# Reordering steps in a four-layer transformer kernel: pair differences, modulation fold, angle table and index scores

### What does this kernel compute?

```python
def _dsa(q, k, v, qi, ki, wi):                      # block 1: sparse attention, one of three mixers
    ...
    def one_block(inp):
        qn, qin, win, n = inp
        tq = n * BLOCK + jnp.arange(BLOCK)
        rel = jax.nn.relu(jnp.einsum('bqhd,bsd->bqhs', qin, ki).astype(jnp.float32))
        score = jnp.einsum('bqh,bqhs->bqs', win.astype(jnp.float32), rel) * idx_scale
        ...
        _, sel = lax.top_k(score, n_sel)            # n_sel = 128
...
def first_block(x, c, ln1, ln2, w_mod, b_mod, w_in, ...):
    c_act = jax.nn.silu(c)
    for l in range(DEPTH):
        mod = c_act @ w_mod[l] + b_mod[l]           # (1024) @ (1024 x 6144)
        sh1, sc1, g1, sh2, sc2, g2 = [m[:, None, :] for m in jnp.split(mod, 6, axis=-1)]
        h = _rms(x, ln1[l]) * (1 + sc1) + sh1
        x = x + g1 * _mixing(h, w_in[l], ...)
        h = _rms(x, ln2[l]) * (1 + sc2) + sh2
        x = x + g2 * _swiglu(h, w_gate[l], w_up[l], w_down[l])
    return x
...
def _rope_tables_2(positions):                      # block 2: positions are an input
    inv_freq = 1.0 / (ROPE_THETA ** (jnp.arange(0, MLA_ROPE, 2, dtype=jnp.float32) / MLA_ROPE))
    ang = positions.astype(jnp.float32)[..., None] * inv_freq
    return jnp.cos(ang), jnp.sin(ang)
```

### What does the change do?

In a feed-forward step the differences of a pair of hidden tiles (`turn`) are put ahead of the modulation piece of the same unit. The product that folds the modulation sums, and what takes it over, come one unit later. The angle table, one step after unit 35 of the last layer of block 1, is made in three steps after units 13, 15 and 17, with its sine on ScalarE after unit 19, and its scratch lies in another buffer. The six index score pairs, which stood together behind tile 5, stand two each inside tiles 5, 6 and 7.

```diff
@@ -307,6 +307,7 @@
+ANGLES_AT = {13: [("angles", 0)], 15: [("angles", 1)], 17: [("angles", 2)], 19: [("sine",)]}
 PIECE_AT1, PIECE_AT2 = tuple(range(1, 12)) + tuple(range(20, 33)), tuple(range(1, 25))
@@ -314,20 +315,20 @@
     for t, u in enumerate(units):
-        if when and t == when[-1] + 2:
+        if when and t == when[-1] + 3:
             o.append(("mb", at))
         o.append(("unit",) + u)
         turn += closes(u)
         if t + 2 < len(units):
             o.append(("S",) + units[t + 2])
+        if u[0] == "gu" and u[2] == wide - 1:
+            o.append(("turn", u[1]))
         if t in when:
             p = when.index(t)
             o += [("ma", 2 * p), ("ma", 2 * p + 1), ("mt", p)]
-        if when and t == when[-1] + 1:
+        if when and t == when[-1] + 2:
             at = 4 * ((turn + 1) % 2)
             o.append(("mm", at))
-        if u[0] == "gu" and u[2] == wide - 1:
-            o.append(("turn", u[1]))
         o += after(t)
@@ -353,11 +354,10 @@
     for m in range(8):
         if (l, m) == (0, 2):
             o.append(("tables",))
-        o += [st for part in tile(m) for st in part]
+        for q, part in enumerate(tile(m)):
+            o += part + ([("idx", m - 4, q // 2)] if m >= 5 and q % 2 else [])
         if m == 3:
             o += [("projv", i) for i in range(QT)]
-        if m == 5:
-            o += [("idx", i, hp) for i in range(1, QT) for hp in range(2)]
         if m >= 6:
             o += [st for chunk_ in rounds[:6] for st in chunk_]
             rounds = rounds[6:]
@@ -387,7 +387,7 @@
-        return o + ([("angles",)] if (l, t) == (DEPTH - 1, len(FFN1) - 3) else [])
+        return o + (ANGLES_AT.get(t, []) if l == DEPTH - 1 else [])
@@ -1778,10 +1778,9 @@
-                    elif kind == "angles":
+                    elif kind == "sine":
                         act.wait_ge(pos_ready, 1)
                         act.activation(tab[64:96, :, :], tab[64:96, :, :], ACT.Sin).then_inc(pos_ready, 1)
-                        act.preload_act_table_set("natural_log_exp_and_others")
@@ -2177,12 +2176,14 @@
                     elif kind == "angles":
-                        dve.wait_ge(pos_in, 16)
                         rows = slice(64, 96)
-                        pf, turns, ang = sqb[rows, 0, :], sqb[rows, 1, :], yB[rows, 0, :]
-                        link(dve.tensor_copy(pf, posi[rows, :]))
-                        link(dve.tensor_scalar(ang, pf, cst[rows, C_MISC + 4:C_MISC + 5], None, ALU.mult))
-                        for t, quarter in ((0, 0.25), (1, 0.0)):
+                        pf, turns, ang = [yB[rows, j, :] for j in range(3)]
+                        if st[1] == 0:
+                            dve.wait_ge(pos_in, 16)
+                            link(dve.tensor_copy(pf, posi[rows, :]))
+                            link(dve.tensor_scalar(ang, pf, cst[rows, C_MISC + 4:C_MISC + 5], None, ALU.mult))
+                        else:
+                            t, quarter = ((0, 0.25), (1, 0.0))[st[1] - 1]
                             a = tab[rows, t, :]
                             link(dve.tensor_scalar(turns, ang, 1.0 / TWO_PI, quarter, ALU.mult, ALU.add))
...
                             if t == 0:
                                 link(ins)
-                        ins.then_inc(pos_ready, 1)
+                            else:
+                                ins.then_inc(pos_ready, 1)
```

### What does the profiler show before the change?

The page is one execution under the profiler, slowest core; times in us unless marked ns, Lnnn a source line. Parts: engine busy times, 40 slices in busy tenths (PEclk is TensorE's granted clock), DMA queues, the critical chain, the costliest instruction groups (busy, mean ns, idle before and its releaser), DMA issues.

```text
span 3234.2 us, 34034 instructions
## 1 busy us (share of the span) xinstructions
PE 3009.4 (93%) x12282; PEld 2164.4 (67%) x12282; DVE 1803.9 (56%) x3823; ACT 773.2 (24%) x1801; POOL 931.8 (29%) x802
## 2 busy tenths in 40 slices
PE   7988999999899799999989998899998998899997
PEld 3445578888644567888754355788884345688886
DVE  1484359568438646947952634787924444551333
ACT  2244320000124442000022244210112235420111
POOL 0220124443312013444420301344440210243442
PEclk9997899999999799999989989999999998899998
DMA  5105125335211002434421101154421110122221
GB/s 219 71 27 183 52 87 184 107 131 179 105 52 53 27 27 91 172 128 143 147 88 55 52 27 61 65 200 158 169 105 48 35 52 27 53 79 81 101 79 53
DMA packets 39223, 304.93 MB, mean 94 GB/s; under 512 B 4352, under 2 KB 4480, under 8 KB 24848
## 3 DMA queue, kind: packets, MB, share of 16 engines
q1 hardware_dynamic: 39024, 302.68, 25.9%
q0 software_dynamic: 32, 0.07, 0.0%
HBM read 300.63 MB, written 2.10 MB: 94 GB/s over the span
## 4 chain that ended last, share of the span: by engine, by line
PE 71%; DVE 16%; ACT 5%; issue 3%; DMA 3%; POOL 1%; DVEq 0%; SPq 0%; ACTq 0%; POOLq 0%
PE bank L1077 37%; PE bank L1057 9%; PE bank L1405 7%; PE bank L1131 3%; PE bank L1223 3%; DVE nw L2033 3%; DMA ring<-in_slabs 2%; DVE sel L2272 1%; DVE m L2271 1%; PE bank L1538 1%; PE bank L1273 1%; DVE SPT L2336 1%; ACT SPT L1725 1%; PE bank L1260 1%; PE bank L1188 1%
## 5 line engine op out<-in xcount | busy, mean ns | idle before, releaser
L962 POOL TENSOR_TENSOR SPT<-ring 128x512 f32<-128x512 f32 (+2 forms) x140 | 175.6, 1254 | 964.7 <-DMA ring<-in_slabs 503.4
L1077 PE MATMUL bank<-U,ring 128*128 128x256 f32 x1728 | 409.6, 382 | 12.6 <-DVE U L2067 10.7
L1077 PEld LDWEIGHTS bank<-U,ring 128*128 128x128 f32 x1728 | 330.3, 191 | 60.2 <-DVE U L2067 12.3
L2033 DVE SCALAR_TENSOR_TENSOR nw<-sel,c,nw 128x256 f32<-128x256 f32 x504 | 329.5, 654 | 37.6 <-DMA sel<-in_mod_pieces 19.9
L1077 PE MATMUL bank<-U,SPT 128*128 128x256 f32 x1296 | 313.1, 381 | 5.3 <-POOL SPT L967 5.3
L1077 PEld LDWEIGHTS bank<-U,SPT 128*128 128x128 f32 x1296 | 247.4, 191 | 40.9 <-POOL SPT L967 6.9
L1405 PE MATMUL bank<-hT,ring 128*128 128x512 f32 x544 | 252.6, 609 | 6.8 <-ACT hT L1842 6.8
L1077 PE MATMUL bank<-hT,SPT 128*128 128x256 f32 x1088 | 257.0, 379 | 0.0
L1223 PE MATMUL bank<-hT,ring 128*128 128x512 f32 x512 | 242.8, 617 | 4.7 <-ACT hT L1621 4.7
L1077 PE MATMUL bank<-hT,ring 128*128 128x256 f32 x1088 | 246.0, 379 | 0.0
L2093 DVE TENSOR_TENSOR rb<-bank,nw 128x256 f32<-128x256 f32 x108 | 45.6, 422 | 354.2 <-PE bank L1077 257.4
(11 more groups left out here) (343 smaller groups left out, 4658.7 us busy)
## 6 DMA issues: line engine op xcount, KB each, us to landing
ring<-in_slabs SPq DMA_DIRECT2D x88, 2048.0 KB, 8.3
sel<-in_mod_pieces SPq DMA_DIRECT2D x144, 512.0 KB, 4.7
ring<-in_slabs SPq DMA_DIRECT2D x8, 1536.0 KB, 6.7
ring<-in_slabs SPq DMA_DIRECT2D x8, 1280.0 KB, 8.9
ring<-in_slabs SPq DMA_DIRECT2D x2, 2080.0 KB, 8.5
ring<-in_slabs SPq DMA_DIRECT2D x2, 1808.0 KB, 9.2
ring<-in_slabs SPq DMA_DIRECT2D x2, 1664.0 KB, 7.6
cst<-in_consts SPq DMA_DIRECT2D x1, 2112.0 KB, 14.6
```

The lines of the kernel that those rows point to most:

```text
L962: pool.tensor_tensor(e1, a21, a22, ALU.add).then_inc(*pool_order.up())
L1077: mm = pe.matmul(into[j][:, c:c + HALF], lhs[:, k, :], rhs[:, k, :], start=(begin and k == 0), stop=(end and k == kp - 1))
L2033: ins = dve.scalar_tensor_tensor(a, w[:, k, :], c[:, j:j + 1], a, ALU.mult, ALU.add)
```

### How long did it take before?

| | before |
|---|---|
| time, median of 3 runs | 3231.54 us (3217.03 to 3239.86) |
| profiled execution | 3235.96 us, its span 3234.2 us |
| TensorE matmul (PE) busy | 3009.4 us, 93% |
| VectorE (DVE) busy | 1803.9 us, 56% |
| ScalarE (ACT) busy | 773.2 us, 24% |
| GpSimd (POOL) busy | 931.8 us, 29% |
| mean granted TensorE clock | 0.952 |
| chain that ended last | PE 71%, DVE 16%, ACT 5%, issue 3%, DMA 3%, POOL 1% |

### What happened to the run time?

Change in run time: +0.68%.

The changed kernel is slower: 3256.81 us, the median of six runs (3248.32 to 3315.46), against 3232.64 us before, in six runs too (3217.03 to 3239.86). The ratio is 1.0068, with a 95% interval of 1.0052 to 1.0085; it leaves out the run of 3315.46 us, which fell in a slower state of the chip at a lower granted clock (0.914 against 0.952 to 0.957). The profiled execution took 3252.95 us, its span is 3251.2 us, 17.0 us above that of before. The forecast was 3209 us.

A forecast was written before the change was run, and what follows sets the result against it. TensorE, busy for 93% of the span, was taken to bound the kernel, each part priced by the TensorE wait it removes: 9 + 5.9 + 3.5 + 6 = 24.4 us, less 2, gives 22 us and 3209 us, range 3194 to 3226 us.

The forecast's parts named there:

- The differences gain 9 us: First block, before each down projection: differences moved ahead of the modulation pieces remove four TensorE waits, 10.7 us, 9 counted.
- Two us given back to the slab sums: TensorE reaches the slab sums sooner and waits longer on them: 2 us subtracted from the 24.4 us of gains.
- The fold gains 5.9 us: Folding the modulation sums one unit later gives the fold a whole unit to finish; two TensorE waits, 5.9 us, all counted.
- The index scores gain 6 us: Projected tiles: TensorE waits 7.9 us in four waits on the index scores; 6 counted, as VectorE's work does not shrink.
- The feared pile-up on VectorE: Projected tiles: index work and top-k rounds make VectorE lag, stopping ScalarE's evacuations and TensorE's rotations some 15 us per layer.
- The angle table gains 3.5 us: Between block 1's last down projection and its sum of squares: TensorE waited 4.6 us after the late table; 3.5 counted.
- The other side: VectorE's lag in the projected tiles eats the 22 us gain, ending at about 3240 us; no chance given for this case.

### Why was the prediction wrong?

**The main cause.** Putting the pair differences ahead of the modulation piece makes the kernel slower, because SyncE issues transfers from one list, and in it the next weight slab stands behind a transfer of a modulation piece that must wait until VectorE has consumed the piece before it. The earlier differences make VectorE consume that piece later. With the differences alone moved, the kernel took 3268.09 us, 1.0120 (1.0095 to 1.0146) of before; with everything changed but the differences put back it took 3215.9 us, 40.9 us less than the changed kernel and 16.7 us less than before, so this one move outweighs what the other three gained. With the differences left ahead, and each slab issued in front of the two piece transfers that had stood just ahead of it, it took 3176.4 us, and the 51.3 us that TensorE's feed-forward products had waited for slabs and slab sums were gone. So what costs is not the early differences themselves but the slab that the later piece holds up.

**"The differences gain 9 us."** This is the step that failed: the prediction counted the move as a gain of 9 us, and it was a loss. The price was read off TensorE's waits on late differences (10.7 us before). These did vanish, but the prediction did not ask what the piece, now later, would hold up: in the pair of units that was followed in both traces, a slab was issued and landed 4.3 us later, where TensorE had already waited 1.61 us for that slab's sums before the change. Waits on slabs and sums rose from 15.0 to 51.3 us. Measured, the move lost 35 us alone and 41 us together with the other parts (39 and 37 us by the ratios to the kernel before). With the slabs issued first the same move gains 20.9 us (3197.25 us with the differences behind the piece, 3176.4 us with them ahead), about double the forecast: it does remove waits, and what decided its sign was the order of SyncE's list.

**Two things lengthened what stands ahead of the piece.** The differences read and write SBUF, and where a GpSimd sum runs they take up to 1.37 us instead of 0.42 us each: the busy time of all differences rose from 141.7 to 211.0 us, while that of the pieces, which used to meet the sums, fell from 377.4 to 315.9 us. VectorE's total barely moved (1803.9 to 1812.7 us), so it gave no warning. The Trainium skill, "SBUF — State Buffer", section "SBUF: two separate sides", says that VectorE operations with two SBUF inputs and GpSimd operations that read SBUF take a shared pair of ports as an exclusive lock for a whole instruction. The trace agrees: of the four stretched differences of one pair, started at 483.24, 484.64, 486.05 and 487.46 us, each ends 0.27 to 0.29 us after one of GpSimd's sums of 1.33 to 1.59 us. Second, in the second block the differences wait for ScalarE's squares, 1.82 us a time, with the piece now behind them; this fell in the stretch that lost the most, 17.1 us. Neither is dear by itself: with the slabs issued first both remained (up to 1.38 us a difference, 52.8 us of waits on squares), and the kernel took only 3176.4 us.

**"Two us given back to the slab sums."** The prediction allowed for longer waits on slab sums and mis-sized them: with the waits on the slabs themselves they grew by 36.3 us. It reckoned only with TensorE arriving sooner, and not with slabs arriving later.

**The clock.** A wait is not the whole of its price. In the first feed-forward part of the changed kernel idle time grew by 5.4 us, and the same matmuls took 8.6 us more at a mean granted clock of 0.97 instead of 0.99. The prediction's terms were waits removed, with no price for the clock beside them, and that undersized the index scores too.

**"The fold gains 5.9 us."** Wrong: with the fold alone later the kernel took 3235.8 us, ratio 1.0007 (0.9992 to 1.0021). The two waits on the fold were gone, and the waits on slabs and sums were 5.0 us longer (20.0 against 15.0 us), all of it in the two feed-forward parts that had a wait on the fold. So TensorE only stood at another place.

**"The index scores gain 6 us."** The direction was right and the size off: alone they gave 13 us (0.9961, 0.9946 to 0.9975). The term assumed a gain in both layers; it came wholly from the first. There the time up to the feed-forward part was 17.2 us shorter in the trace, 3.9 us of it idle time of TensorE and 13.3 us matmul time, at a granted clock of 0.94 instead of 0.91. Only 4.8 us of this lie where the scores and the first rounds stand. Another 11.6 us lie some 150 us further on, where the list of steps is unchanged and the same matmuls ran at a granted clock of 0.90 instead of 0.73; the prediction had no term for that, and no run shows by what path the earlier stretch sets the clock there. In the second layer the mixer took 377.72 us against 376.84 us, though the wait was gone there too. The feared pile-up on VectorE did not come.

**"The angle table gains 3.5 us."** Right in direction and too small at the place itself, open for the whole kernel. The wait of 4.6 us is gone and ScalarE's sine now runs at 1455.4 us, far from the end of block 1. From block 1's last product to block 2's first projection matmul TensorE took 14.3 to 14.5 us in the four profiled kernels with the table at its old place and 8.5 to 10.1 us in the four without, 4 to 6 us less. What the three portions cost where they now stand was not measured: the index scores, the fold and the table together were only 3.7 us below the index scores alone, within the noise.

**The other side.** The prediction's strongest road to a slower kernel was VectorE's lag in the projected tiles. The loss came in the feed-forward parts, by a list of transfers that the prediction never followed, and so its range ended at 3226 us, below the kernel before. That the change stayed within 1%, to which it gave 0.75, is luck. So is it that the other three parts together were worth what their terms added up to, 15.4 us (3215.9 against 3232.64 us, 16.7 us): the index scores gave twice their term and the fold nothing.

### What carries over to other kernels?

Before a step is moved on an engine with time to spare, look for what waits on the step that it overtakes, and follow that to the end: here a buffer's release, a transfer, and the transfer behind it in the same list. If the trace already shows short waits on that chain, it has no slack, and a delay of a few us comes back on TensorE; issue the urgent transfer ahead of the one that must wait for its buffer. And a wait that is removed is a gain only if the next wait behind it, on another chain, does not end at the same time.

### What did the runs show that was not expected?

- With the index scores spread, the time up to the first feed-forward part had 3.9 us less idle time on TensorE and 13.3 us less matmul time: mean granted clock 0.91 without the spread, 0.94 with it. Both figures mix stretches at the two levels, 1.2 and 2.4 GHz. In the stretch of the scores itself TensorE had idled for 4 of 14 us at 0.76 before; in the changed kernel it was busy throughout, at 1.00:

```profile
114.00:134.00 20.00, 20.00 (x56) 8.04 (x55) 12.21 (x16) 8.79 (x18) 7.94 (x6) 1.00 0.01 2
```

But 12.5 of the 13.3 us lie in a later stretch with the same work, here in the kernel before and then with the index scores alone spread. The changed kernel has it at 0.90 too. Why the clock there follows a change made some 150 us earlier is not shown:

```profile
293.40:370.10 76.70, 72.83 (x335) 43.89 (x328) 25.17 (x79) 32.18 (x75) 6.76 (x16) 0.73 0.37 138
```

```profile
287.80:352.90 65.10, 60.30 (x335) 36.78 (x328) 25.01 (x79) 31.68 (x75) 6.78 (x16) 0.90 0.44 162
```

- Moving steps past each other did not remove the contention between VectorE and GpSimd: VectorE's stretched time went over from the pieces (down 61.5 us) to the differences (up 69.3 us), with GpSimd's sum of busy time unchanged (931.8 and 934.3 us).
